# Mixer A's three-tap convolution on VectorE instead of TensorE, and layer norm's normalising one chunk earlier

## The diff under test

The three diagonal matmuls, the diagonal weights, the identity matrix and their banks' second use are gone. VectorE computes the convolution of the same chunk in fp32, in four passes over 1024 columns: tap 0 times `ca`, two multiply-adds with taps 1 and 2, and the product with a_b. `ca` is fp32 now; `ab` and `ca` have one buffer each instead of two. Layer norm's `zmul` and `zadd` for its chunks 0 to 7 stand in chunks 3 to 6 of mixer A instead of 4 to 7.

```diff
# buffers
-    ab = [reg(O_S + 4096 * i, 4096) for i in range(2)]
-    ca = [reg(O_S + 16896 + 3072 * i, 3072, BF16) for i in range(2)]
+    ab = reg(O_S, 4096)
+    c3 = reg(O_S + 4096, 4096)
+    ca = reg(O_S + 16896, 6144)
# TensorE
-        def conv_a(j):
-            e.wait_ge(s_dd, j + 1)
-            e.wait_ge(ac_dve, 5 * j + 5)
-            for tt in range(2):
-                e.wait_ge(ab_dve, min(2 * j + 2 + tt + 1, 16))
-                if j == NJ - 1:
-                    e.wait_ge(c3_dve, 2 * j - 1 + tt)
-                mm(e, bank[6 + tt][:, :], [(dd[j % 2][:, k, :], ca[j % 2][:, TQ * (2 * tt + k):TQ * (2 * tt + k) + 512]) for k in range(3)]
-                   ).then_inc(c3_full, 1)
...
                     e.wait_ge(ab_dve, 2 * (j - 1) + tt + 1)
-                    if j >= 2:
-                        e.wait_ge(c3_dve, 2 * (j - 2) + tt + 1)
...
-            if j:
-                conv_a(j - 1)
             if j == 1:
-                e.wait_ge(c3_dve, 2)
+                e.wait_ge(ab_dve, 4)
                 sums()
-        conv_a(7)
...
             if c == 0:
-                e.wait_ge(c3_dve, 16)
+                e.wait_ge(c3_dve, NJ)
# GpSimd (the identity matrix, its memset and affine_select are gone too)
         for j in range(NJ):
-            cw3 = prm[:, P_CA + j * 3:P_CA + (j + 1) * 3].unsqueeze(2).to_broadcast([128, 3, 128])
-            if j >= 2:
-                e.wait_ge(c3_full, 2 * (j - 1))
-            e.tensor_tensor(out=dd[j % 2], in0=id3a, in1=cw3, op=ALU.mult).then_inc(s_dd, 1)
-            if j >= 4:
-                zmul(2 * (j - 4))
-                zmul(2 * (j - 4) + 1)
+            if 3 <= j < 7:
+                zmul(2 * (j - 3))
+                zmul(2 * (j - 3) + 1)
             loads_after(("ab", j))
# VectorE
-        def ya_mul(j):
-            for tt in range(2):
-                e.wait_ge(c3_full, 2 * j + tt + 1)
-                if j == 0:
-                    e.wait_ge(cv_full, 16)
-                e.tensor_tensor(out=yaT[:, j, half[tt]], in0=bank[6 + tt][:, :], in1=ab[j % 2][:, half[tt]], op=ALU.mult).then_inc(c3_dve, 1)
+        def conv_a(j):
+
+            taps = prm[:, P_CA + 3 * j:P_CA + 3 * j + 3]
+            e.wait_ge(ac_dve, 5 * j + 5)
+            e.tensor_scalar(out=c3, in0=ca[:, 0:T], scalar1=taps[:, 0:1], scalar2=None, op0=ALU.mult).then_inc(c3_tap, 1)
+            for k in (1, 2):
+                e.wait_ge(c3_tap, 3 * j + k)
+                e.scalar_tensor_tensor(out=c3, in0=ca[:, TQ * k:TQ * k + T], scalar=taps[:, k:k + 1], in1=c3,
+                                       op0=ALU.mult, op1=ALU.add).then_inc(c3_tap, 1)
+            e.wait_ge(c3_tap, 3 * j + 3)
+            e.wait_ge(ab_dve, 2 * j + 2)
+            e.tensor_tensor(out=yaT[:, j, :], in0=c3, in1=ab, op=ALU.mult).then_inc(c3_dve, 1)
...
-                if j >= 2:
-                    e.wait_ge(c3_full, 2 * (j - 1))
+                if j:
+                    e.wait_ge(c3_tap, 3 * j)
...
             for tt in range(2):
                 e.wait_ge(ab_full, 2 * j + tt + 1)
-                e.tensor_tensor(out=v2(ab[j % 2][:, half[tt]]), in0=v2(bank[6 + tt][:, :]), in1=rh(tt), op=ALU.mult).then_inc(ab_dve, 1)
-            if j:
-                e.wait_ge(ab_dve, 2 * j)
-                ya_mul(j - 1)
+                if j:
+                    e.wait_ge(c3_dve, j)
+                e.tensor_tensor(out=v2(ab[:, half[tt]]), in0=v2(bank[6 + tt][:, :]), in1=rh(tt), op=ALU.mult).then_inc(ab_dve, 1)
+            conv_a(j)
...
-            if j >= 4:
-                zadd(2 * (j - 4))
-                zadd(2 * (j - 4) + 1)
-        e.wait_ge(ab_dve, 16)
-        ya_mul(7)
+            if 3 <= j < 7:
+                zadd(2 * (j - 3))
+                zadd(2 * (j - 3) + 1)
+        e.wait_ge(c3_dve, NJ)
# SyncE, ahead of the loads of the residual
-        e.wait_ge(c3_full, 16)
+        e.wait_ge(ah_dve, 24)
```

More of the change, by code:

```diff
@@ L241, in build @@
     prm = reg(O_P, NPRM * 4)
-    ident = reg(O_P + 1696, 256, BF16)
     ones = reg(O_P + 1952, 512)
@@ L263, in build @@
     rq2 = reg(O_S + 37344, TE * 4).rearrange("p (q t) -> p q t", q=NP)
-    dd = [reg(O_S + 41568 + 768 * i, 768, BF16).rearrange("p (k c) -> p k c", k=3) for i in range(2)]
-    identf = reg(O_S + 43168, 512)
     s1, s2 = reg(O_M + 14336, 4096), reg(O_M + 18432, 4096)
@@ L310, in build @@
     d_out = sem("d_out")
-    s_idf, s_idn, s_cst, s_mask = sem("s_idf"), sem("s_idn"), sem("s_cst"), sem("s_mask")
+    s_idn, s_cst, s_mask = sem("s_idn"), sem("s_cst"), sem("s_mask")
     x_g, x_sq, x_add, x_ss, x_std, x_inv, x_r2 = (sem("x_g"), sem("x_sq"), sem("x_add"), sem("x_ss"), sem("x_std"), sem("x_inv"),
@@ L317, in build @@
     ah_full, ah_dve, ac_full, ac_dve = sem("ah_full"), sem("ah_dve"), sem("ac_full"), sem("ac_dve")
-    ab_full, ab_dve, s_dd, c3_full, c3_dve = sem("ab_full"), sem("ab_dve"), sem("s_dd"), sem("c3_full"), sem("c3_dve")
+    ab_full, ab_dve, c3_tap, c3_dve = sem("ab_full"), sem("ab_dve"), sem("c3_tap"), sem("c3_dve")
     l_full, l_mean, l_msq, l_var, l_std, l_inv, l_nm = (sem("l_full"), sem("l_mean"), sem("l_msq"), sem("l_var"), sem("l_std"),
@@ L695, in gpsimd_program @@
         e.memset(epsl, LN_EPS).then_inc(s_cst, 1)
[L696 to L699, removed]
         e.memset(maskf, 0.0).then_inc(s_mask, 1)
@@ L752, in diag @@
                             in1=tab[:, i, :].unsqueeze(2).to_broadcast([128, ND * NP, 32]), op=ALU.mult).then_inc(s_diag, 1)
-        e.wait_ge(s_idn, 2)
+        e.wait_ge(s_idn, 1)
         e.wait_ge(d_tab, 16)
@@ L776, in gpsimd_program @@
         loads_after(("gv", 7))
-        id3a = ident.unsqueeze(1).to_broadcast([128, 3, 128])
         def zmul(j):
@@ L1017, in vector_program @@
     def vector_program(e):
-        e.wait_ge(s_idf, 2)
-        e.tensor_copy(out=ident, in_=identf).then_inc(s_idn, 1)
         e.wait_ge(s_mask, 5)
@@ L1133, in vector_program @@
                 e.wait_ge(ah_dve, 3 * j + h + 1)
-                if j >= 2:
-                    e.wait_ge(c3_full, 2 * (j - 1))
+                if j:
+                    e.wait_ge(c3_tap, 3 * j)
                 if h == 0:
-                    e.tensor_tensor(out=ca[j % 2][:, 2 * TQ:4 * TQ], in0=bank[3][:, :], in1=ah[:, 0:512], op=ALU.mult).then_inc(ac_dve, 1)
+                    e.tensor_tensor(out=ca[:, 2 * TQ:4 * TQ], in0=bank[3][:, :], in1=ah[:, 0:512], op=ALU.mult).then_inc(ac_dve, 1)
                 else:
@@ L1140, in vector_program @@
                         q = (h - 1, h + 3)[s]
-                        e.tensor_tensor(out=ca[j % 2][:, TQ * q:TQ * q + TQ], in0=bank[3 + h][:, s:s + TQ], in1=ah[:, c0 + s:c0 + s + TQ],
+                        e.tensor_tensor(out=ca[:, TQ * q:TQ * q + TQ], in0=bank[3 + h][:, s:s + TQ], in1=ah[:, c0 + s:c0 + s + TQ],
                                         op=ALU.mult).then_inc(ac_dve, 1)
```

## The program it belongs to

```python
n = rmsnorm(h, g_mix)
a_h, a_b, a_c, glu_v, glu_g, gate_a, gate_b = split(n @ w_in)      # 4 x 1024, 1024, 2048, 2048 columns
y_a = a_b * causal_dwconv3(a_c * a_h, conv_a_w)                    # 3 taps, one weight per tap and channel
y_a = y_a @ w_out_a
u = (glu_v + bv) * sigmoid(glu_g + bg)
v = causal_dwconv31(u, conf_dw_w) + conf_dw_b
v = silu(layernorm(v, conf_ln_g, conf_ln_b))
y_b = v @ w_pw_b + b_pw_b
m = sigmoid(gate_a) * y_a + sigmoid(gate_b) * y_b
h = h + m @ w_o                                                    # then SwiGLU, per-layer inputs, final norm
```

## The kernel as it stood

| what | value |
|---|---|
| time, median of 2 | 1936.34 us |
| the profiled execution: its time / its span on the slowest core | 1936.12 us / 1934.5 us |
| spans of the cores | 1928.9 to 1934.5 us |
| busy share of the span: TensorE, VectorE, ScalarE, GpSimd | 95%, 33%, 17%, 28% |
| idle time of TensorE before the matmuls of line 393 | 40.2 us, most of it for transfers inside SBUF (20.5 us) |
| one chunk of mixer A, 381.3 to 404.0 us: busy TensorE, VectorE, ScalarE, GpSimd | 22.31, 8.98, 4.04, 7.12 us of 22.70 |
| 404.0 to 435.3 us (last convolution to the first y_b): busy TensorE; its granted clock | 23.05 of 31.30 us; 0.85 (1.00 in the chunks before) |
| VectorE, product with a_b, 512 columns out of PSUM (line 1110) | 691 ns each, 16 of them |

### One profiled run, no edit

The page is one execution under the profiler, slowest core; times in us unless marked ns, Lnnn a source line. Parts: engine busy times, 40 slices in busy tenths (PEclk is TensorE's granted clock), DMA queues, the critical chain, the costliest instruction groups (busy, mean ns, idle before and its releaser), DMA issues.

```text
span 1934.5 us, 26035 instructions; the slowest of 8 cores (1928.9 to 1934.5 us)
## 1 busy us (share of the span) xinstructions
PE 1836.1 (95%) x9446; PEld 946.9 (49%) x9582; DVE 645.6 (33%) x1016; ACT 327.1 (17%) x533; POOL 543.1 (28%) x570
## 2 busy tenths in 40 slices
PE   4869999989999999999999999999999999999986
PEld 3658755544444444444444444444444444444465
DVE  4635223422222222122522322322232232224576
ACT  3322200211111112331000000000000000036333
POOL 1267712212112113442122022112202211246332
PEclk9889999999999999999999999999999999999998
DMA  8563354532553537868534533534443453332322
GB/s 197 107 99 58 68 95 71 93 75 46 86 89 66 88 66 122 183 116 135 88 66 87 88 66 66 99 55 87 88 77 55 88 87 66 66 65 38 62 88 88
DMA packets 60364, 165.80 MB, mean 86 GB/s; under 512 B 8912, under 2 KB 21328, under 8 KB 60240
## 3 DMA queue, kind: packets, MB, share of 16 engines
q0 software_dynamic: 36720, 133.71, 41.0%
q1 hardware_dynamic: 23520, 30.42, 5.3%
HBM read 285.14 MB, written 8.39 MB: 152 GB/s over the span
## 4 chain that ended last, share of the span: by engine, by line
PE 86%; DVE 5%; SPq 3%; issue 2%; DMA 2%; ACT 1%; POOL 0%; DVEq 0%; ACTq 0%; POOLq 0%
PE bank L393 60%; PE bank L616 16%; PE bank L597 6%; PE bank L665 3%; SPq L1297 2%; PE bank L426 1%; SPq L1303 1%; DVE big L1241 1%; DMA big<-big 1%; DVE big L1028 1%; DMA big<-x_ph 1%; DVE big L1060 0%; POOL big L859 0%; DMA big<-wflat 0%; DVE big L1040 0%
## 5 line engine op out<-in xcount | busy, mean ns | idle before, releaser
L393 PE MATMUL bank<-big 128*128 128x512 bf16 (+4 forms) x6275 | 1259.4, 358 | 40.2 <-DMA big<-big 20.5
L393 PEld LDWEIGHTS bank<-big 128*128 128x128 bf16 (+1 forms) x6368 | 629.0, 99 | 648.0 <-issue 48.0
L616 PE MATMUL bank<-big 128*128 128x512 bf16 x1381 | 316.3, 379 | 2.7 <-DVE big L1201 1.3
L720 POOL DMA_DIRECT2D big<-wflat x254 | 139.8, 557 | 395.1 <-PE bank L393 341.0
L829 POOL TENSOR_TENSOR big<-big 128x512 f32<-128x512 f32 x88 | 111.1, 1263 | 445.1 <-ACT big L964 445.1
L616 PEld LDWEIGHTS bank<-big 128*128 128x128 bf16 x1408 | 137.7, 98 | 167.6 <-issue 1.8
L1226 DVE TENSOR_TENSOR big<-big,bank 128x512 f32<-128x512 f32 x192 | 131.9, 687 | 169.2 <-PE bank L393 169.1
L964 ACT ACTIVATE big<-big 128x512 f32<-128x512 f32 x88 | 55.4, 629 | 785.7 <-DVE big L1214 785.7
L1217 DVE TENSOR_TENSOR big<-bank,big 128x512 bf16<-128x512 f32 x88 | 60.9, 692 | 243.2 <-PE bank L393 232.7
L1214 DVE TENSOR_TENSOR big<-bank,big 128x512 f32<-128x512 f32 x88 | 60.9, 692 | 232.9 <-PE bank L616 232.8
L665 PE MATMUL bank<-big 128*128 128x256 bf16 (+1 forms) x762 | 119.2, 309 | 1.5 <-DVE big L1226 1.2
(11 more groups left out here) (99 smaller groups left out, 755.1 us busy)
## 6 DMA issues: line engine op xcount, KB each, us to landing
big<-wflat POOLq DMA_DIRECT2D x254, 512.0 KB, 7.1
big<-x_ph SPq DMA_DIRECT2D x16, 528.0 KB, 9.0
big<-x_res SPq DMA_DIRECT2D x16, 512.0 KB, 4.7
out<-big SPq DMA_DIRECT2D x4, 1024.0 KB, 4.2
out<-big SPq DMA_DIRECT2D x8, 512.0 KB, 3.0
big<-big SPq DMA_DIRECT2D x128, 16.5 KB, 4.5
big<-big SPq DMA_DIRECT2D x128, 16.0 KB, 2.4
big<-taps SPq DMA_DIRECT2D x1, 576.0 KB, 11.7
```

The costliest lines, as they stand in the source:

```text
L393: r = e.matmul(out, lhsT=l, rhs=rh, start=(i == 0), stop=(i == n - 1))
L616: r = e.matmul(bank[tt][:, :], lhsT=w[:, kc, :], rhs=hg(kc)[:, half[tt]], start=(kc == 0), stop=(kc == 15))
L720: e.dma_start(out=slots[SLOT_OF[i]], in_=w_d[:, i * SLOT:(i + 1) * SLOT]).then_inc(d_w[SLOT_OF[i]], 16)
```

## Expected

The prediction took TensorE to bound mixer A, with VectorE working 8.98 us of a 22.70 us chunk. Its terms, 10.8 + 2.6 + 0.9 + 9.8 = 24.1 us, brought 1936.3 to 1912 us, within 1905 to 1920.

## On the chip

The kernel now needs 1.3% less time.

The changed kernel takes 1911.29 us (median) where the kernel before takes 1937.42 us; the ratio is 0.9866 with a 95% interval of 0.9849 to 0.9883, so 1.3% faster. The medians, over six and seven executions, include some in which one die ran at a lower clock and took longer, and the ratio and the profiles are those of the others.

A forecast was written before the change was run, and what follows sets the result against it.

The forecast's parts named there:

- The main cause: In mixer A: TensorE binds, with VectorE working 8.98 us of a 22.70 us chunk; TensorE binds afterwards too.
- The gain in each chunk: In seven chunks of mixer A: a 0.88 us gap and three diagonal matmuls (0.66 us) go, 1.54 x 7 = 10.8 us.
- The gain after the last chunk: From the end of the last a_b to the first gate matmul: six matmuls and their two waits go, 2.64 us.
- A shorter wait before the sums of the layer norm: In chunk 1 of mixer A: the sums wait for one eviction of a_b instead of two, about 0.9 us less.
- The first y_b: At its first matmuls: 7.71 us idle for the last small transfer and slow matmuls behind it go, 9.8 us.
- the convolution's terms: In mixer A and just after it: forecast gains of 10.8 us, 2.6 us and 0.9 us.
- The transfers will start some 16 us earlier: Small transfers before the first y_b: start earlier by a chunk less the new work, so idle time and slow matmuls go.
- No new wait follows: VectorE in mixer A: 3.6 us added a chunk, 12.6 us busy of about 21, makes TensorE wait for nothing new.
- The prediction's way to the other side: In mixer A: VectorE's fp32 passes and GpSimd's multiplications delay each other, chunks of say 28 us, 1968 us in all.

## Afterwards

### Why the prediction held, and which of its terms did not

The prediction said 1912 us, the kernel takes 1911.29. The main cause stands: TensorE bound mixer A, and the change took two things from its path, on the slowest core about 14 us of diagonal matmuls with their waits, and about 10 us at the first y_b. They are separate causes: with the normalising alone moved, and the diagonal matmuls left, the kernel took 1925.05 us against 1934.83 for the kernel before on the same chip. By cause the forecast is close, 14.3 us against 14.1 and 9.8 against 10.2. But inside the first of them most terms were off, and that they cancelled was luck:

- The gain in each chunk, a gap of 0.88 us at the eviction of a_b and three diagonal matmuls, 1.54 us. A chunk lost 1.75 us, 22.66 against 20.91. The gap already held the other three matmuls, which left 0.23 us for the wait. With the same six matmuls put where nothing had to be waited for, a chunk took 22.2 us: the work is 1.29 us and the wait 0.46. Six chunks gave 10.5 us, where six times 1.54 are 9.2.
- The gain after the last chunk, 2.6 us from the end of its a_b to the first matmul of the gate stage, beside seven chunks before it. That stretch already held the seventh chunk's convolution with the eighth's, so one chunk was counted twice, 1.5 us too much. And the reading of the stretch was too short: its last three diagonal matmuls opened the piece that was taken for the gate stage. Between two evictions that both kernels have, the stretch took 10.41 us and takes 6.84, so it gave 3.6 us.
- A shorter wait before the sums of the layer norm, 0.9 us. It gave nothing: the interval with the sums shrank by 1.74 us like the others, and TensorE waits 1.23 us before them as it did.
- The first y_b, 9.8 us. It was 9.6 us there, and 0.6 more directly behind it. The mechanism is as forecast: in the kernel before, TensorE stood 7.71 us for the last small transfer, and the granted clock of the first eight matmuls behind it was 0.50, the lower of its two levels, 1.2 GHz. They took 3.57 us where such eight take 1.73 (0.216 us each, as in a whole gate chunk of 96 in 20.72 us). The Trainium skill, "TensorE: Matmul & The Clock Gate", section "What's actually happening", describes the engine's clock as gated down to 1.2 GHz after idleness and released by activity; by that rule an idle gap costs more than its length, and the trace agrees.
- Not forecast: 0.5 us before mixer A. It isn't shown to come from the change: on cores 0 and 3 of the same two executions it is -1.2 and 3.2 us.

In sum 24.1 us forecast, 24.7 us found on core 6. In the convolution's terms 2.4 us too much stood against 2.2 us too little; the rest is 0.4 us at the first y_b and the 0.5 before mixer A.

"The transfers will start some 16 us earlier": they end 15.3 us earlier, counted from the last eviction of a_b (27.0 us after it before, 11.7 us after it now). ScalarE's last silu, whose results they carry, starts 17.8 us earlier (3.7 us after that eviction before, 14.1 us ahead of it now). The change needs this: with the convolution moved and the normalising left where it was the kernel took 1931.3 us, and TensorE waited 19.4 us for the first y_b instead of 7.7. SyncE issues 128 transfers in 85 to 88 us, one after the other, and four chunks of the faster mixer A last 83.6 us. Of the convolution's 14 us some 4 arrived (1931.3 against 1934.83); the rest went into the longer wait and the slow matmuls behind it, and of the 11.7 us by which the wait grew the late queue made 5.0. The prediction added the two parts up and did not say that the first needs the second; its sum is right because both were made together.

"No new wait follows" from VectorE's passes: right for this kernel. VectorE is busy 11.6 us of a 20.9 us chunk (8.98 of 22.7 before; 12.6 had been forecast), all sixteen multiply-adds took 1283 to 1286 ns, and GpSimd's multiplications took a median of 2348 ns, as before (2357). The prediction's way to the other side, the two engines holding each other up, is a real mechanism, which the tap passes of this kernel escape by their order in time. With the tap passes done twice more in each chunk, they met GpSimd's multiplications: a pass of 0.75 us took 2.65, chunks lasted 22.37 us, and the kernel took 1915.73 us. Mixer A up to the first y_b took 174.8 us there and takes 170.3 in the changed kernel. The Trainium skill, "SBUF — State Buffer", section "Who interferes with whom", says that VectorE and GpSimd share a port pair, and that a VectorE instruction with two SBUF inputs, or one in a two-port mode, and a GpSimd instruction that reads SBUF block each other; the trace agrees, with 1.9 us added to either kind of pass. That the shared ports are the cause was not tested by itself.

### What to carry to other kernels

Read the gap at a hand-over from the distance between events in the chain, and count a piece of work once: a stretch after the loop may already hold an iteration of it, and counting the matmuls of a piece shows where the next stage really begins. Before shortening a stage, look at what runs beside it in a fixed time, here a queue of 128 small transfers of 0.63 us each; what becomes the longest when the stage shrinks decides how much of the gain arrives, and starting it earlier may be worth more than the stage's own saving. Work may move to an engine that is 40% busy, but keep passes over SBUF on VectorE apart in time from GpSimd's: busy time alone does not tell whether it is free.

### What the runs showed of the hardware

- An fp32 pass of 1024 columns from SBUF to SBUF takes VectorE 0.78 us as a multiplication by a per-partition scalar, 1.28 us as a multiply-add of two tensors, and 1.23 us as a product of two tensors with a bf16 result.
- Against a GpSimd multiplication of two fp32 tensors of 1024 columns (2.34 us when nothing meets it) the first took 2.65 us, against two of them in a row 5.53 us, and a multiply-add of 256 columns took 2.60 us instead of 0.42. VectorE's evictions out of PSUM, with one input in SBUF, kept their 0.69 us throughout.
- SyncE issues one small transfer of 16 KB every 0.63 us, with now and then one of 1.2 to 2.1 us; over 128 that makes 85 to 88 us on the slowest core of each of the six traces.
